# Softmax weights as a diagonal matrix in the transposing matmul of a sparse-attention stage

### What is the reference?

```python
def masked_softmax(s, mask):
    ...
    e = jnp.exp(s - m)
    d = jnp.sum(e, axis=-1, keepdims=True)
    return e / jnp.where(d > 0, d, 1.0)
...
    o = jnp.einsum('bkgtn,bnkd->btkgd', p.astype(v.dtype), v)
...
    g = jax.nn.sigmoid(gates.astype(jnp.float32)).reshape(b, tq, B_KV_HEADS, B_GROUP, 3)
    o = g[..., 0:1] * o_cmp + g[..., 1:2] * o_slc + g[..., 2:3] * o_win
```

### What does the change do?

The scaling passes of GpSimd and VectorE are gone. For each unit GpSimd makes three 128x128 diagonal matrices, one for each branch, with the row factors on the diagonal. TensorE multiplies each block of exponentials (stationary) by its branch's diagonal (moving) in an ordinary fp32 matmul, where it was a transposition with the identity; what lands in PSUM is the scaled block, transposed.

```diff
+        DIAG = reg(28880, 4, 3 * P)
...
             for n in range(len(units)):
-                i = units[n][0]
-                if by_pool(n):
-                    pool.wait_ge(rg_here, n + 1)
-                    for c, cols in spans(i):
-                        part = SS[n % SCORES][:, cols]
-                        ins = pool.tensor_scalar(part, part, RG[:, n % SCORES, c:c + 1], None, ALU.mult)
-                    ins.then_inc(pw_pool, 1)
+                if n >= 4:
+                    pool.wait_ge(t_full, group_at[n // 2 - 1])
+                pool.wait_ge(rg_here, n + 1)
+                pool.tensor_tensor(DIAG[:, n % 4, :].rearrange("p (c q) -> p c q", q=P),
+                                   ident.unsqueeze(1).to_broadcast([P, 3, P]),
+                                   RG[:, n % SCORES, :].unsqueeze(2).to_broadcast([P, 3, P]), ALU.mult).then_inc(diag_here, 1)
...
                     dve.tensor_tensor(rg, rg, gate, ALU.mult).then_inc(rg_here, 1)
-                if by_pool(n):
-                    return
-                dve.wait_ge(rg_here, n + 1)
-                for c, cols in spans(i):
-                    part = SS[n % SCORES][:, cols]
-                    ins = dve.tensor_scalar(part, part, rg[:, c:c + 1], None, ALU.mult)
-                ins.then_inc(pw_here, 1)
...
-                for n in (2 * m, 2 * m + 1):
-                    pe.wait_ge(pw_pool if by_pool(n) else pw_here, weigh_turn(n) + 1)
+                pe.wait_ge(diag_here, 2 * m + 2)
...
                         rows_out = NCP if kind == "cmp" else P
+                        branch = ("cmp", "slc", "win").index(kind)
                         for k in range(2):
-                            ins = pe.transpose(PS[0:rows_out, TURN_BANKS[turn % 3], (2 * b + k) * P:(2 * b + k + 1) * P],
-                                               SS[(2 * m + k) % SCORES][:, c:c + rows_out], ident)
+                            ins = pe.matmul(PS[0:rows_out, TURN_BANKS[turn % 3], (2 * b + k) * P:(2 * b + k + 1) * P],
+                                            SS[(2 * m + k) % SCORES][:, c:c + rows_out],
+                                            DIAG[:, (2 * m + k) % 4, branch * P:(branch + 1) * P], start=True, stop=True)
```

More of the change, by code:

```diff
@@ L390, in program @@
         oth_here = sem("oth_here")
-        pw_pool = sem("pw_pool")
         qh_here = sem("qh_here")
@@ L425, in program @@
         rd_here = sem("rd_here")
-        pw_here = sem("pw_here")
+        diag_here = sem("diag_here")
         up_in = sem("up_in")
@@ L562, in program @@
         SCORES, TURNED = 6, 4
[L564 to L570, removed]
         TURN_BANKS = (4, 5, 7)
```

### Where does the old version spend its time?

How to read it: one execution, slowest core, us unless ns; L and a number is a source line. 1 busy time by engine, 2 the same in 40 slices (tenths; PEclk the granted TensorE clock), 3 DMA queues, 4 the chain that set the end, 5 groups by cost and what they waited for, 6 DMA issues and landing times.

```text
span 2778.6 us, 47340 instructions
## 1 busy us (share of the span) xinstructions
PE 2596.5 (93%) x18601; PEld 1858.0 (67%) x18601; DVE 1801.8 (65%) x2588; ACT 1080.8 (39%) x1568; POOL 732.0 (26%) x729
## 2 busy tenths in 40 slices
PE   7888888899787799999999999999999999999996
PEld 4667667655565556677678668666666686687675
DVE  7364665425999845786675778533447676785687
ACT  7464654321777733332332334211123323332332
POOL 1240403313444400333231432011102332332321
PEclk9989999999999889999999999999999999999998
DMA  4222223355000031111111112111111111111112
GB/s 159 69 70 70 66 67 120 99 182 150 1 1 1 1 114 53 49 38 65 53 46 62 46 53 66 54 45 53 54 46 54 42 65 46 53 46 60 54 44 84
DMA packets 118132, 173.73 MB, mean 63 GB/s; under 512 B 17505, under 2 KB 86482, under 8 KB 117586
## 3 DMA queue, kind: packets, MB, share of 16 engines
q1 hardware_dynamic: 97218, 150.90, 16.4%
q0 software_dynamic: 3792, 12.58, 1.4%
q10 hardware_dynamic: 16960, 8.16, 1.0%
HBM read 161.47 MB, written 14.30 MB: 63 GB/s over the span
## 4 chain that ended last, share of the span: by engine, by line
PE 70%; DVE 14%; SPq 5%; issue 5%; ACT 5%; DMA 1%; POOL 1%; DVEq 0%; ACTq 0%; POOLq 0%
PE PS L2177 49%; PE PS L2646 12%; ACT xT L1021 3%; DVE R L1774 2%; PE PS L2224 2%; SPq L673 2%; PE PS L2289 1%; SPq L676 1%; DVE R L1753 1%; SPq L592 1%; SPq L587 1%; PE PS L2522 1%; PE PS L2460 1%; DVE R L2071 1%; DVE W L1927 1%
## 5 line engine op out<-in xcount | busy, mean ns | idle before, releaser
L2177 PE MATMUL PS<-hT,R 128*128 128x344 f16 x9936 | 1460.5, 310 | 20.2 <-DVE R L648 17.7
L2177 PEld LDWEIGHTS PS<-hT,R 128*128 128x128 f16 x9936 | 973.4, 98 | 503.1 <-issue 19.9
L642 ACT ACTIVATE R<-W 128x1024 f16<-128x1024 f32 x158 | 166.4, 1054 | 709.8 <-PE PS L2177 664.7
L2646 PE MATMUL PS<-R 128*128 128x258 f16 x3360 | 372.9, 273 | 2.3 <-DVE xT L1946 2.2
L2646 PEld LDWEIGHTS PS<-R 128*128 128x128 f16 x3360 | 325.8, 97 | 48.8 <-DVE xT L1946 4.0
L648 DVE SCALAR_TENSOR_TENSOR R<-W,R 128x1024 f16<-128x1024 f32 x158 | 228.5, 1447 | 138.6 <-ACT R L642 138.1
L1900 DVE SCALAR_TENSOR_TENSOR R<-R 128x1024 f32<-128x1024 f32 x192 | 265.3, 1382 | 18.2 <-ACT R L1277 12.8
L916 POOL COPY R<-R 128x2 f32<-128x2 f32 x88 | 92.4, 1050 | 624.1 <-DVE R L2071 624.1
L2071 DVE SCALAR_TENSOR_TENSOR R<-PS,R 128x1032 f32<-128x1032 f32 x88 | 108.2, 1229 | 218.8 <-PE PS L2177 218.7
L924 POOL TENSOR_TENSOR R<-R 128x516 f16<-128x516 f32 (+2 forms) x82 | 185.4, 2274 | 231.1 <-ACT R L1288 231.1
L2177 PE MATMUL PS<-R 128*128 128x344 f16 x1368 | 202.6, 311 | 6.6 <-DVE R L2046 2.9
(11 more groups left out here) (314 smaller groups left out, 3080.1 us busy)
## 6 DMA issues: line engine op xcount, KB each, us to landing
W<-wk SPq DMA_DIRECT2D x154, 512.0 KB, 3.3
xT<-cmp_t SPq DMA_DIRECT2D x256, 64.0 KB, 1.8
xT<-x SPq DMA_DIRECT2D x16, 516.0 KB, 7.7
W<-wdn SPq DMA_DIRECT2D x16, 512.0 KB, 3.6
W<-wdn SPq DMA_DIRECT2D x16, 384.0 KB, 3.1
W<-wdn SPq DMA_DIRECT2D x16, 320.0 KB, 2.9
o_y<-hT SPq DMA_DIRECT2D x6, 688.0 KB, 3.4
o_win_s<-state_win POOLq DMA_DIRECT2D x1, 4088.0 KB, 23.9
```

The source lines that it names most:

```text
L642: act.activation(to[:, n, 0, :], W[:, n, :], ACT.Copy, scale=UNIT).then_inc(wh_here, 1)
L2177: ins = pe.matmul(wide(u)[:, m, :], weights[half], src[:, other, m * TW:(m + 1) * TW], start=(first and half == other == 0), stop=(last an ...
L2646: ins = pe.matmul(out[:, m, :], WB[:, n, half, q * P:(q + 1) * P], rows[:, other, m * HW:(m + 1) * HW], start=(n in (0, 1, 4) and q == hal ...
```

### How fast was the old version?

| | before |
|---|---|
| median of 3 runs | 2778.16 us (2777.63 to 2779.33) |
| the profiled execution | 2780.29 us, its span 2778.6 us |
| TensorE busy over the span | 2596.5 us, 93% |
| VectorE busy | 1801.8 us, 65% |
| ScalarE busy | 1080.8 us, 39% |
| GpSimd busy | 732.0 us, 26% |
| mean granted TensorE clock | 0.975 |

### What was predicted before the run?

The prediction took VectorE as nearest its limit before the change and TensorE as the limit in the large pairs after. From 2,778 us, +16 us (large pairs) and about -6 us (small) gave net +10 and 2787 us, range 2764 to 2808.

### What happened to the run time?

The kernel now needs 0.58% more time.

The changed kernel takes 2794.04 us (median of 4 runs, 2791.77 to 2799.58) where the kernel before takes 2778.74 us (median of 4, 2777.63 to 2779.81). The ratio is 1.0058, 95% interval 1.0041 to 1.0075: slower by 0.6%, inside the range that was given and on the side that was forecast. The profiled execution took 2791.77 us, its span is 2790.1 us against 2778.6, so the trace holds 11.5 us of the difference.

What follows compares the result with a forecast made beforehand.

Steps and rivals of the forecast that it cites:

- the range that was given: Whole kernel: 2764 to 2808 us, around a predicted 2787 us.
- the side that was forecast: Whole kernel: slower, chance 0.55; faster by over 0.2% had 0.29, within 0.2% had 0.16.
- A product leaves two records and a transposition one: TensorE, 592 blocks: each grows by one record of 0.11 to 0.12 us, 65 to 70 us more work.
- VectorE's scaling pass: Attention stage: the pass on every second unit goes, some 45 us of VectorE and perhaps 30 us of the chain.
- TensorE becomes the limit in the large pairs: 16 large pairs: with some 0.7 us of stalls left each, they grow by about 1 us, +16 us.
- The strongest way to the other side: TensorE had waited for VectorE's pass, now runs without gaps, and small pairs gain fully: about 2768 us; no separate chance given.
- In the small pairs TensorE stays idle: 16 small pairs: TensorE stays idle and they lose part of VectorE's pass, about -6 us.
- The diagonal is in time: GpSimd, each unit: making the diagonal, 384 elements, takes an estimated 1.1 us and is in time.
- Net +10 us, 2787: Whole kernel: +16 us in large pairs and about -6 us in small ones, net +10, giving 2787 us.

### Why was the prediction right?

**The main cause.** Each of the 592 transpositions of 128x128 blocks became an fp32 matmul, which leaves two records in TensorE's trace where the transposition left one, and TensorE, which had idle time in this stage (busy for 217.96 of 281 us before), became its limit. TensorE's busy time for these blocks rose from 89.7 to 167.1 us, and from 730 to 850 us it is busy for 120.00 of 120.00 us. With the transposition put back into the changed kernel, diagonals and their waits kept, the kernel took 2748.5 us, 33.2 us less than the kernel before (2781.7 us on that chip) and some 49 us less than the changed kernel would take there (an estimate: 1.0058 x 2781.7 = 2797.8 us). With the product put alone into the kernel before, scaling passes kept, it took 2804.4 us, 22.8 us more. So removing the scaling passes was worth 33 us where TensorE had room, diagonals paid for, and the second record cost more than that. Where the products fill TensorE, the same removal is worth an estimated 7 us (2804.4 against 2797.8 us).

**Point by point.** The large pairs are the 16 pairs of units of query tiles 7 to 4, the small ones the 16 of tiles 3 to 0; a pair's time runs from one pair's last copy out of PSUM to the next pair's.

- *A product leaves two records and a transposition one; the second costs 0.11 to 0.12 us a block, 65 to 70 us in all.* Right in kind, a little small. It was read from fp32 products of an earlier stage. In groups of four the spacing is 0.90 / 8 = 0.11 us a record, but the three groups at a large pair's head take 3.16 / 24 = 0.13, and the busy time grew by 77.4 us, 0.13 a block. The Trainium skill, page "FP8 and Floating Point Precision", section "TensorE Precision Notes", says that a true fp32 product takes four passes through the array; with a column a cycle at 2.4 GHz (the fp16 products with the values, 256 columns, start 0.11 us apart here) that gives an estimate of 0.213 us for 128 columns, and the trace's 0.90 / 4 = 0.225 us a product agrees. How four passes would lie in two records, no run here shows.
- *VectorE's scaling pass, some 45 us of its work and perhaps 30 us of the chain of waits, goes.* Right in size. The pass was busy for 42.9 us in the trace of before, and VectorE's busy time in the stage fell by 34.9 us. The 33.2 us that the relief was worth with transpositions also hold GpSimd's pass, which went with it, and the collision told below.
- *TensorE becomes the limit in the large pairs, and they grow by about 1 us each, 16 us in all.* Right in mechanism: they grew by 13.2 us over the 15 pairs behind the first, 0.9 us each. The sum behind it does not give what it says: TensorE's own work, put at 11.5 us for a pair of 26 blocks, plus 0.7 us of stalls, less a pair of 11.7 us, is 0.5 us a pair, 8 us in all. Such pairs had taken 10.9 to 11.5 us and took 11.8 to 12.1, with no idle time left and the products somewhat longer than assumed. That the stated 16 us lie so near is in part luck.
- *The strongest way to the other side: TensorE had waited for VectorE's pass and would now run without gaps, 2768 us.* Half true: TensorE did run without gaps in the large pairs, but its work alone is longer than the old pair.
- *In the small pairs TensorE stays idle, and they lose part of VectorE's pass, -6 us.* This step failed in its reason and its size. They came out at +0.2 us, and that from two things that the prediction did not have. First, three of them had been held up in the kernel before by a collision of VectorE's scaling pass with GpSimd (told below), which went with the pass: moving GpSimd's work out of the way in the kernel before gave 7.6 us over all four places. With that taken out of the kernel before, its small pairs take 99.97 us, and the changed kernel's 106.28 us are a growth of 6.3 us. Second, TensorE did not have idle time to give: from 910 to 970 us it is busy for 58.1 of 60 us.
- *The diagonal is in time.* Right in the large pairs, wrong in the small. It was sized as 1.1 us and takes 0.83, but a short pair gives it little to hide behind: the chain there runs from VectorE's row factors through GpSimd's product to TensorE's first group. With transpositions in the place of the products, the kernel was 7.7 us faster without the diagonal than with it (2740.8 against 2748.5 us); the large pairs took 141.17 us in both, the small ones 85.07 and 91.56. In the changed kernel the cost was not isolated; TensorE waited for diagonals for 3.8 us in all.
- *Net +10 us, 2787.* Measured +15.3 us, 2794.04. The large pairs and the sign were right; the gain of the small pairs, which made the estimate too low, did not come. The nearness of the number is partly luck: against the kernel before with the collision taken out (2774.1 us) the changed kernel would be an estimated 23.7 us slower, and the prediction had no collision in it.

### What carries over to other kernels?

A product that "comes for free" with a transposition was not free here in fp32: count the records that one fp32 matmul leaves in the same trace, and compare them with those of a transposition, before the multiplication is moved there. Here the fold took 0.13 us a block from TensorE to save work on two engines beside it; once TensorE's own work in a pair was longer than the old pair, that relief fell from 33 us to an estimated 7. Divide the stage by the size of its units: an operation that hides behind a long unit (the diagonal, 0.83 us) stood on the chain of a short one.

### What did the runs show of the hardware that was not expected?

**VectorE's scaling pass stood still while GpSimd's subtraction ran.** In the kernel before, a VectorE instruction that usually takes 0.55 us (640 columns) or 0.35 (256) averaged 1.53 and 1.33 us where the subtraction stood against one of two; with GpSimd's work held back by one wait they took 0.55 and 0.35 again, and the kernel went from 2781.7 to 2774.1 us. The Trainium skill, page "SBUF — State Buffer", section "Who interferes with whom", says that VectorE in a two-port mode, which such an operation with a scalar can enter, and GpSimd share a pair of ports, and that the second to issue waits for the first to finish; the trace agrees that one of them stood still: VectorE's three instructions, begun at 852.36, end at 855.52 us, and GpSimd's subtraction ran from 852.39 to 854.54, 2.15 us, as long as without the collision. It does not show the order: VectorE's recorded start is 0.03 us the earlier, and VectorE was the one that waited. That the pass was in a two-port mode, no run here shows.

**A transposition is half an fp32 product here.** These traces show a factor of about two: one record against two of the same spacing, 0.15 against 0.28 us of busy time a block. The Trainium skill, page "TensorE: Matmul & The Clock Gate", section "Terms", calls the transposing mode four times faster for fp32, without saying than what; against an fp32 product, the measurement here says two.

**TensorE's clock stayed up longer in the changed kernel.** The granted clock of the kernel before, in stretches of 20 us near the end of the stage:

```profile
890.00:910.00 20.00, 16.09 (x127) 12.72 (x127) 18.12 (x64) 13.49 (x40) 7.47 (x8) 0.91 0.01 1
...
950.00:970.00 20.00, 14.69 (x107) 10.18 (x108) 16.24 (x91) 14.17 (x57) 7.12 (x12) 0.76 0.01 2
970.00:990.00 20.00, 14.17 (x64) 7.38 (x63) 13.80 (x38) 10.73 (x25) 1.62 (x3) 0.56 0.77 289
```

and of the changed kernel:

```profile
890.00:910.00 20.00, 20.00 (x168) 16.45 (x168) 16.12 (x55) 15.13 (x43) 6.73 (x7) 1.00 0.00 1
...
950.00:970.00 20.00, 18.58 (x154) 12.91 (x153) 14.88 (x75) 15.34 (x60) 8.33 (x9) 1.00 0.01 2
970.00:990.00 20.00, 14.55 (x91) 9.59 (x92) 9.64 (x57) 10.33 (x41) 5.57 (x7) 0.87 0.40 154
```

Before, the mean lies between the levels of 1.2 and 2.4 GHz in both of these stretches of the stage (TensorE busy for 16.1 and 14.7 of 20 us), though from 930 to 950 us it is 1.00, with TensorE busy for 12.7. After, it is at 2.4 GHz until 970 us (busy for 18.6 to 20) and falls in the last pairs, where the eight records of a group take 2.28 us at 981.53 after 1.30 us at 976.22 us. What this was worth was not isolated; it is in the times of the small pairs on both sides.
